# Modulation of layer 0 computed in the shadow of its own load, the rest moved into the merge

**Trace summary.** The page is one execution under the profiler, slowest core; times in us unless marked ns, Lnnn a source line. Parts: engine busy times, 40 slices in busy tenths (PEclk is TensorE's granted clock), DMA queues, the critical chain, the costliest instruction groups (busy, mean ns, idle before and its releaser), DMA issues.

```text
span 1744.7 us, 28313 instructions; the slowest of 8 cores (1738.5 to 1744.7 us)
## 1 busy us (share of the span) xinstructions
PE 1560.9 (89%) x8769; PEld 777.6 (45%) x8928; DVE 901.4 (52%) x1650; ACT 694.6 (40%) x1591; POOL 287.9 (17%) x343
## 2 busy tenths in 40 slices
PE   2349999999887999999985899999988999999996
PEld 1124444555543444444443444445554444444443
DVE  0186665566642344444488765556664344444455
ACT  0283442666731222222287334156673322222244
POOL 2000000133401110100053000013341101000035
PEclk8559999999998999999997899999998999999999
DMA  9980131200198515503295213030006505053055
GB/s 141 204 175 2 26 52 15 35 1 2 29 132 108 61 19 68 61 1 50 59 243 178 43 26 52 1 49 1 1 3 96 61 1 61 1 61 50 1 201 198
DMA packets 104804, 112.01 MB, mean 64 GB/s; under 512 B 8842, under 2 KB 93322, under 8 KB 104656
## 3 DMA queue, kind: packets, MB, share of 16 engines
q0 software_dynamic: 84528, 61.18, 27.4%
q1 hardware_dynamic: 20132, 49.02, 8.6%
HBM read 151.59 MB, written 19.78 MB: 98 GB/s over the span
## 4 chain that ended last, share of the span: by engine, by line
PE 77%; DVE 7%; issue 5%; ACT 4%; DMA 4%; another core or an unknown queue 1%; POOL 1%; DVEq 0%; ACTq 0%; POOLq 0%
PE bank L348 70%; DMA arena<-ada_w 4%; PE bank L579 2%; DVE arena L1052 1%; DVE arena L967 1%; PE bank L556 1%; PE bank L558 1%; DVE arena L971 1%; PE bank L564 1%; ACT arena L678 1%; PE bank L593 1%; PE bank L639 1%; ACT arena L738 1%; DVE arena L1231 0%
## 5 line engine op out<-in xcount | busy, mean ns | idle before, releaser
L348 PE MATMUL bank<-arena 128*128 128x512 bf16 (+2 forms) x7137 | 1405.7, 354 | 63.4 <-DMA arena<-ada_w 45.5
L348 PEld LDWEIGHTS bank<-arena 128*128 128x128 bf16 (+2 forms) x7296 | 638.8, 99 | 784.8 <-issue 110.5
L1196 DVE TENSOR_TENSOR arena<-bank,arena 128x512 f32<-128x512 f32 (+1 forms) x240 | 142.9, 599 | 317.2 <-PE bank L348 311.5
L856 ACT ACTIVATE arena<-bank 128x512 f32<-128x512 f32 (+1 forms) x240 | 125.2, 523 | 440.0 <-DVE arena L1203 215.8
L1312 POOL TENSOR_SCALAR arena<-arena 128x256 bf16<-128x256 f32 x120 | 110.0, 932 | 43.8 <-DVE arena L1152 43.8
L1364 POOL TENSOR_TENSOR arena<-arena 128x1024 f32<-128x1024 f32 (+1 forms) x34 | 80.0, 2352 | 153.4 <-DVE arena L1236 131.2
L1096 DVE TENSOR_TENSOR arena<-arena,bank 128x512 bf16<-128x512 bf16 (+1 forms) x80 | 46.1, 594 | 81.1 <-ACT bank L762 81.1
L762 ACT ACTIVATE bank<-bank 128x512 f32<-128x512 f32 (+1 forms) x80 | 39.5, 508 | 100.1 <-PE bank L348 100.1
L423 PE MATMUL bank<-arena 128*128 128x128 bf16 (+1 forms) x272 | 28.6, 270 | 56.2 <-ACT arena L694 48.7
L1287 POOL DMA_DIRECT2D arena<-w_in x22 | 19.4, 886 | 345.1 <-PE bank L348 212.7
L1170 DVE SCALAR_TENSOR_TENSOR arena<-bank,arena 128x256 bf16<-128x256 f32 (+1 forms) x136 | 56.4, 478 | 29.9 <-ACT arena L817 27.0
(11 more groups left out here) (124 smaller groups left out, 1287.7 us busy)
## 6 DMA issues: line engine op xcount, KB each, us to landing
arena<-w_in POOLq DMA_DIRECT2D x22, 1024.0 KB, 18.0
arena<-xin SPq DMA_DIRECT2D x32, 512.0 KB, 12.7
arena<-ada_w POOLq DMA_DIRECT2D x12, 1024.0 KB, 26.5
arena<-w_in POOLq DMA_DIRECT2D x24, 512.0 KB, 14.9
x1s<-arena SPq DMA_DIRECT2D x16, 512.0 KB, 13.3
arena<-x1s SPq DMA_DIRECT2D x16, 512.0 KB, 5.8
y<-arena SPq DMA_DIRECT2D x16, 512.0 KB, 4.0
arena<-w_oc POOLq DMA_DIRECT2D x8, 512.0 KB, 8.9
```

Source lines behind the costliest of these rows:

```text
L348: ins = pe.matmul(out, lhsT=lhs(k), rhs=rhs(k), start=(k == 0), stop=(k == n - 1))
L856: act.activation(out=gsg[i][:, 0:Wd], in_=banks[bank("M.g", l, dm, bi, i)][:, 0:Wd], func=AF.Sigmoid).then_inc(*ev("act_M", "M.sig", l, dm ...
L1196: dve.tensor_tensor(out=t_, in0=p, in1=gsg[i][:, 0:Wd], op=ALU.mult).then_inc(*ev("dve_M", "M.mul", l, dm, bi, i))
```

**Old kernel.**

| what | before |
|---|---|
| profiled execution: time, span | 1746.22 us, 1744.7 us (8 cores: 1738.5 to 1744.7) |
| busy share of PE, DVE, ACT, POOL | 89%, 52%, 40%, 17% |
| granted TensorE clock in the mean, this core | 0.946 |
| PE waited for the load of ada_w | 45.5 us, 8 times |
| queue of the casting loads (q0): MB, share of the span | 61.18, 27.4% |
| queue of the plain loads and stores (q1): MB, share of the span | 49.02, 8.6% |
| PE busy, 80 to 100 us; granted clock | 6.71 us; 0.50 |
| DVE busy, 100 to 120 us | 18.32 us |
| PE busy, 160 to 180 us; granted clock | 19.89 us; 1.00 |

**Reference program.**

```python
def mixer_layer(x, c, pool_hist, gla_state, pos0, lp):
    ...
    shift, scale, gate = ada_modulation(c, ada_w, ada_b)  # silu(c) @ w + b, w is 1024 x 3072
    h = rmsnorm(x, pre_g) * (1.0 + scale) + shift
    z = h @ w_in                                          # 1024 x 8720
    a, g_a, u, v_b, g_b, q, k, v_c, g_c, z_lr, g_m = split_cols(z)
    y_a, new_hist = pool_mixer(a, pool_hist, pos0, pool_w, pool_scale)      # branch A
    y_a = y_a * jax.nn.silu(g_a)
    y_b, v_rows = sgu_mixer(u, v_b, sgu_g, sgu_w, sgu_b)                    # branch B
    y_b = y_b * jax.nn.silu(g_b)
    ...
    o, new_state = gla_scan(...)                                            # branch C
    y_c = rmsnorm(o, gla_g).reshape(B, T, D_CV) * jax.nn.silu(g_c)
    gm = jax.nn.sigmoid(g_m)
    m = (gm[..., :D_MODEL] * (y_a @ w_oa) + gm[..., D_MODEL:2 * D_MODEL] * (y_b @ w_ob)
         + gm[..., 2 * D_MODEL:] * (y_c @ w_oc))                            # the merge
    out = m @ w_out
    x = x + gate * rmsnorm(out, post_g)                                     # the output stage
    return x, new_hist, new_state, v_rows
```

**Patch.** Layer 0's shift and scale (columns 0 to 2047 of ada_w) are no longer loaded as four bf16 column groups but as eight fp32 pieces of 128 rows of the contraction, 1 MB each, by the plain queue, and multiplied in fp32 into four banks at once. Ahead of them the same queue loads the first eight tiles of x; these are squared, scaled, transposed and copied raw into hT meanwhile, and modulated there by eight operations per block of 512 rows once shift and scale are known. The other nine tiles follow the same way inside stage A of layer 0, whose blocks now come in the order 0, 1, 2, 4, 3. The bias and the two norm weights are loaded as rows of 128 and turned into columns by one transpose per layer. The gate of layer 0 and all of layer 1's modulation (8 column groups, still bf16) are computed after the eight steps of layer 0's merge, one group each, through one 8 KB slot, with the weight block as the stationary operand and the two columns of silu(c) as the moving one, so that columns come out directly. Of the vb, u, gb, zl and q loads of layer 0, issued before ahead of stage A, vb is now issued at its step 1 and the others at its step 8.

```diff
--- before.py
+++ after.py
@@ -77,31 +77,31 @@
     def w(l, name, off, size, *after):
         plan.append((l, name, off, size, after))
-    for c in range(6):
-        w(0, ("ada", c), c * K8, K8)
-    w(0, "a", 0 * K8, K8, ("ada.full", 0, 0))
-    w(0, "ga", 1 * K8, K8, ("ada.full", 0, 1))
-    w(0, "vb", 2 * K8, K8, ("ada.full", 0, 2))
-    w(0, "u", 3 * K8, K8, ("ada.full", 0, 3))
-    w(0, "gb", 4 * K8, K8, ("ada.full", 0, 4))
+    w(0, "a", 0 * K8, K8, ("adaw", 4))
+    w(0, "ga", 1 * K8, K8)
+    w(0, "vb", 2 * K8, K8)
+    w(0, "u", 3 * K8, K8)
+    w(0, "gb", 4 * K8, K8)
     w(0, "zl", 6 * K8, 2048, ("zeros",))
-    w(0, "q", 5 * K8, K8, ("ada.full", 0, 5))
+    w(0, "q", 5 * K8, K8)
     w(0, "k", 0 * K8, K8, ("A.full.a", 0, 19))
     w(0, "vc", 1 * K8, 2 * K8, ("A.full.g", 0, 19), ("B.full.v", 0, 16))
     w(0, ("gc", 0), 3 * K8, K8, ("B.full.u", 0, 19))
     w(0, ("gc", 1), 4 * K8, K8, ("B.full.g", 0, 19))
-    w(1, ("ada", 0), 5 * K8, K8, ("C.full.q", 0, 19))
-    w(1, ("ada", 1), 0 * K8, K8, ("C.full.k", 0, 19))
-    w(1, ("ada", 2), 1 * K8, K8, ("C.full.v", 0, 16, 1))
-    w(1, ("ada", 3), 2 * K8, K8, ("C.full.v", 0, 16, 1))
-    w(1, ("ada", 4), 5 * K8, K8, ("ada.full", 1, 0))
-    w(1, ("ada", 5), 0 * K8, K8, ("ada.full", 1, 1))
-    w(0, ("m", 0), 0, 20480, ("ada.full", 1, 5), ("ada.full", 1, 2), ("ada.full", 1, 3))
-    w(0, ("m", 1), 20480, 20480, ("ada.full", 1, 3), ("G.full", 0, 0, 19), ("G.full", 0, 1, 19))
+    w(0, ("m", 0), 0, 20480, ("C.full.k", 0, 19), ("C.full.v", 0, 16, 1))
+    w(0, ("m", 1), 20480, 20480, ("C.full.v", 0, 16, 1), ("G.full", 0, 0, 19), ("G.full", 0, 1, 19))
+    w(0, ("ada", 4), -1, K8, ("C.full.y", 0, 16), ("C.sq", 0, 16, 3))
+    w(0, ("ada", 5), -1, K8, ("adac.full", 0))
     w(0, ("m", 2), 0, 20480, ("M.full.p", 0, 1, 4, 2))
-    w(1, "a", 5 * K8, K8, ("ada.full", 1, 4))
+    w(1, ("ada", 0), -1, K8, ("adac.full", 1))
+    w(1, ("ada", 1), -1, K8, ("adac.full", 2))
+    w(1, "a", 5 * K8, K8, ("C.full.q", 0, 19))
     w(0, ("m", 3), 20480, 20480, ("M.full.p", 0, 3, 4, 2))
+    w(1, ("ada", 2), -1, K8, ("adac.full", 3))
+    w(1, ("ada", 3), -1, K8, ("adac.full", 4))
     w(0, "wout", 0, 2 * K8, ("M.full.p", 0, 5, 4, 2))
+    w(1, ("ada", 4), -1, K8, ("adac.full", 5))
+    w(1, ("ada", 5), -1, K8, ("adac.full", 6))
     w(1, "zl", 6 * K8, 2048, ("C.full.z", 0, 4))
     w(1, "ga", 2 * K8, K8, ("M.full.p", 0, 7, 4, 2))
     w(1, "vb", 3 * K8, K8, ("M.full.p", 0, 7, 4, 2))
...
@@ -356,7 +357,11 @@
                         yield step, s, step - s
                 yield step, None, None
-        P0_L0 = (6, 5, 4, 3, 2, 0)
+
+        XSEQ = (0, 1, 2, 3, 4, 5, 6, 7, 8, 9, 10, 11, 16, 12, 13, 14, 15)
+        XLATE = (8, 9, 10, 11, 16, 12, 13, 14, 15)
+
+        ADAC = ((0, 4), (0, 5), (1, 0), (1, 1), (1, 2), (1, 3), (1, 4), (1, 5))
         OSTG = (10, 9, 8, 7, 6, 5, 4, 3, 2, 0)
         NU = 20
@@ -370,7 +375,7 @@
             return buf[bi % 2][:, :, j * 128:j * 128 + TILES[t][1]]
-        AORD = (0, 4, 1, 2, 3)
+        AORD = (0, 1, 2, 4, 3)
...
@@ -393,25 +403,58 @@
                 ins = pe.transpose(out=banks[b][:, g * 128:(g + 1) * 128], in_=stgs[l][:, g, :], identity=ident_f)
             ins.then_inc(*ev("pe_setup", "WT.full", l))
-        def pe_ada(pe, l):
+        def pe_x0(pe, t):
+
+            c0, R = TILES[t]
+            pe.wait_ge(*at("P0.xn", 0, t))
+            b = fill(pe, "main", ("tp", 0, t), ("P0.raw", 0, t))
+            pv = pbf(b).rearrange("p (k t) -> p k t", t=128)
+            for k in range(8):
+                ins = pe.transpose(out=pv[:, k, 0:R], in_=xnb0[xslot(t)][0:R, k * 128:(k + 1) * 128],
+                                   identity=ident_b[0:R, 0:R])
+            ins.then_inc(*ev("pe_P0", "P0.full", 0, t))
+
+        def pe_head(pe):
+
+            pe.wait_ge(*at("identb"))
             pe.wait_ge(*at("scT"))
-            for cg in range(6):
-                pe.wait_ge(*at("w", l, ("ada", cg)))
-                b = fill(pe, "main", ("ada", l, cg), ("ada.add", l, cg))
-                wv = W[l, ("ada", cg)]
-                mm8(pe, banks[b][0:2, :], lambda k: scT[:, k, :], lambda k: wv[:, k, :]).then_inc(
-                    *ev("pe_ada", "ada.full", l, cg))
-                if cg == 3:
-                    pe_cols(pe, l, 0, 16, ("ada.pre", l))
-            pe_cols(pe, l, 16, 24, ("ada.post", l))
-
-        def pe_cols(pe, l, j0, j1, ready):
-            pe.wait_ge(*at(*ready))
-            b = fill(pe, "main", ("cols", l, j0), ("modc", l, j0))
-            for j in range(j0, j1):
-                ins = pe.transpose(out=banks[b][:, 2 * j:2 * j + 2], in_=mods[l][0:2, j * 128:(j + 1) * 128],
+            for t in range(4):
+                pe_x0(pe, t)
+            ab = [fill(pe, "main", ("ada", 0, cg), ("ada.row", cg)) for cg in range(4)]
+            for c in range(8):
+                pe.wait_ge(*at("adaw", c))
+                for cg in range(4):
+                    ins = pe.matmul(banks[ab[cg]][0:2, :], lhsT=scTf[:, c, :], rhs=adach[c % 4][:, cg * 512:(cg + 1) * 512],
+                                    start=(c == 0), stop=(c == 7))
+                    if c == 7:
+                        ins.then_inc(*ev("pe_ada", "ada.full", 0, cg))
+                if c < 7:
+                    ins.then_inc(*ev("pe_ada", "ada.mm", c))
+                if c < 4:
+                    pe_x0(pe, 4 + c)
+            pe.wait_ge(*at("ada.row", 1))
+            pe.wait_ge(*at("ada.row", 3))
+            b = fill(pe, "main", ("cols",), ("modc", 0, 0))
+            for j in range(16):
+                ins = pe.transpose(out=banks[b][:, 2 * j:2 * j + 2], in_=modr[0:2, j * 128:(j + 1) * 128],
                                    identity=ident_f[0:2, 0:2])
-            ins.then_inc(*ev("pe_ada", "cols.full", l, j0))
+            ins.then_inc(*ev("pe_ada", "cols.full"))
+
+        def pe_late(pe, it):
+
+            for t in {5: (8, 9, 10, 11), 8: (16, 12, 13, 14), 9: (15,)}.get(it, ()):
+                pe_x0(pe, t)
+
+        def pe_adac(pe, i):
+
+            l, cg = ADAC[i]
+            pe.wait_ge(*at("w", l, ("ada", cg)))
+            wv = W[l, ("ada", cg)]
+            b = fill(pe, "main", ("adac", i), ("adac.add", i))
+            for j in range(4):
+                ins = mm8(pe, banks[b][:, 2 * j:2 * j + 2], lambda k: wv[:, k, j * 128:(j + 1) * 128],
+                          lambda k: scT[:, k, :])
+            ins.then_inc(*ev("pe_ada", "adac.full", i))
         def pe_tp(pe, l, t):
...
@@ -451,6 +494,8 @@
                     b = fill(pe, "main", ("A.g", l, it), ("A.silu", l, it))
                     mm8(pe, banks[b][:, 0:Wd], lambda k: wg[:, k, gs], lambda k: hT[:, k, c0:c0 + Wd]).then_inc(
                         *ev("pe_A", "A.full.g", l, it))
+                    if l == 0:
+                        pe_late(pe, it)
                 elif it < 18:
                     pe_A_y(pe, l, it)
@@ -481,6 +526,8 @@
                     *ev("pe_B", "B.full.v", l, t))
                 if t in (0, 1):
                     pe_A_y(pe, l, 18 + t)
+                if t == 2 and l == 0:
+                    pe_small(pe, 0)
             pe.wait_ge(*at("WT", l))
             pe.wait_ge(*at("w", l, "u"))
             pe.wait_ge(*at("w", l, "gb"))
...
@@ -621,6 +667,8 @@
                         mm8(pe, banks[b][:, 0:Wd], lambda k: wo[:, KOFF[i] + k, ds],
                             lambda k: ycat[:, KOFF[i] + k, c0:c0 + Wd], KN[i]).then_inc(
                             *ev("pe_M", "M.full.p", l, dm, bi, i))
+                if l == 0:
+                    pe_adac(pe, dm)
         def pe_O(pe, l):
             wo = W[l, "wout"]
...
@@ -664,6 +708,57 @@
         def act_setup(act):
             act.wait_ge(*at("crow"))
             act.activation(out=crow, in_=crow, func=AF.Silu).then_inc(*ev("act_setup", "crow.silu"))
+            act.wait_ge(*at("ones"))
+
+        def act_x0_sq(act, t):
+            R = TILES[t][1]
+            act.wait_ge(*at("x", 0, t))
+            if XSEQ.index(t) >= 1:
+                act.wait_ge(*at("P0.sq", 0, XSEQ[XSEQ.index(t) - 1]))
+            act.activation(out=junk0[0:R, :], in_=xt[XSEQ.index(t) % 8][0:R, :], func=AF.Square,
+                           accum_out=ssx[0:R, t:t + 1]).then_inc(*ev("act_P0", "P0.sq", 0, t))
+
+        def act_x0_rstd(act, t0, t1, R):
+
+            act.wait_ge(*at("P0.sq", 0, max(range(t0, t1), key=XSEQ.index)))
+            act.activation(out=rsx[0:R, t0:t1], in_=ssx[0:R, t0:t1], func=AF.Ln, bias=epsc[0:R, :], scale=1.0 / D).then_inc(
+                *ev("act_P0", "P0.ln", 0, t0))
+            act.wait_ge(*at("P0.ln", 0, t0))
+            act.activation(out=rsx[0:R, t0:t1], in_=rsx[0:R, t0:t1], func=AF.Exp, scale=-0.5).then_inc(
+                *ev("act_P0", "P0.rstd", 0, t0))
+            for t in range(t0, t1):
+                table[("P0.rstd", 0, t)] = table[("P0.rstd", 0, t0)]
+
+        def act_x0_raw(act, t):
+
+            c0, R = TILES[t]
+            act.wait_ge(*at("P0.full", 0, t))
```

(201 more changed lines are left out.)

34 lines of the change are left out of this document (2 added, 32 removed).

**Estimate beforehand.** Bound taken: the head's chain of waits through ada_w, before which layer 0's branch A cannot start. Sum 1747 - 55 (head) + 7 + 6 (stage A) - 9 (merge) = 1696 us; predicted 1697, range 1681 to 1714.

**Outcome.** Run time went down by 3.5%.

The changed kernel took 1686.1 us, the median of four runs beside a kernel before at 1746.5 us; the ratio is 0.9647, 95% interval 0.9629 to 0.9666. The profiled execution took 1685.3 us with a span of 1683.6 us on its slowest core, and the mean granted clock of that core rose from 0.946 to 0.973. Medians are over all runs and ratios over undisturbed ones: one of the four, at 1929.1 us, had four cores at a lower clock and is left out of the ratio.

What follows compares the result with a forecast made beforehand.

Steps and rivals of the forecast that it cites:

- the first projection of stage A starts at 73 us: Head: branch A should start at 65 to 85 us, taken as 73, a gain of 55 us.
- the work on x beside the load of ada_w: Head: x loads come first, with squares, rstd and transposes done during the ada_w load; part of the 55 us gain.
- 19 to 38 us of fp32 matmuls: Head, TensorE: 32 fp32 matmuls of 512 columns, at least 0.51 us each, twice 0.59 at the low clock, paced by the pieces.
- stage A gives 13 us back: Layer 0's stage A: nine tiles' transposes, 7 to 8 us, and about 6 us of waits move into it.
- the waits: Stage A: some 16 us of VectorE work moves there, more than its idle time, for about 6 us.
- The merge and layer 1 give 9 us net: Layer 1's modulation, holding TensorE about 25 us, goes; 256 two-column matmuls in the merge cost 9 to 27, taken as 16.
- the modulation in one operation: Head: two blocks of one-pass modulation stay behind the ada_w load; the first counted with copies and transposes, about 7 us.

**Why the prediction was right, and for partly wrong reasons.**

The main cause of the 61 us is two pieces of modulation that no longer stand in TensorE's way. Layer 1's modulation no longer stops TensorE between the halves of branch C's gates: put back there as it was, it costs about 27 us by the ratios to the kernel before (0.9800 against 0.9647, give or take 6 us) and 22 by the traces (branch C 26.3 us longer, the merge 4.0 shorter). And layer 0's modulation of x takes one operation per 128 channels of 512 rows instead of two slow ones per tile: with all 17 tiles modulated ahead of stage A, the old two operations made the kernel 21.8 us slower than the new ones (1710.2 against 1688.4 us), and stage B's first statistics 22.8 us later. Together they are 45 to 49 of 61 us, if the parts add up; the second was measured with all tiles ahead of stage A, and not in the changed kernel itself. Putting nine of the tiles off into stage A is worth about 3 us or nothing (0.9666 against 0.9647, overlapping intervals; stage B's first statistics come at 167.6 and 167.4 us).

The rest is about 10 us by the ratios (0.0353 less 0.0153, 0.0124 and 0.0019, times 1747), give or take 7, and 12.6 us by the traces (stage B's first statistics at 203.0 us before and at 190.4 in the run with two operations and all tiles ahead). The likely cause, argued and not shown, is the shorter wait ahead of the first modulation: it started at 83.6 us before and at 63.2 in that run. Which part of this comes from fewer bytes ahead of it, from x no longer waiting for the fourth column group, from the later issue of the vb, u, gb, zl and q loads, or from the order of stage A's blocks, was not taken apart.

Point by point:

- Predicted: the first projection of stage A starts at 73 us, 55 us earlier, because x is worked on beside the load of ada_w and only two blocks of a one-pass modulation stay behind it. It started at 67.6 instead of 127.6 us, 60 earlier, and the first product behind the projections (the pooling product) at 83.4 instead of 136.8, 53.4 earlier. The size held; of its two reasons the second did, and the first, the work on x beside the load of ada_w, fell. With x loaded behind the pieces of ada_w and worked on only after shift and scale, the kernel took 1685.9 us, ratio 0.9622 (0.9605 to 0.9640), and the pooling product came 5.9 us sooner. In that run x was still worked on beside other loads, so overlap as such was not tested. In the changed kernel the modulated first block releases the first projection, and TensorE then stands 4.3 us for stage A's second weight, until 75.4 us.
- Predicted: 19 to 38 us of fp32 matmuls, paced by the load. They took 31.1 us, inside the range by luck. The profile has two records for an fp32 matmul of 512 columns (64 records for 32 matmuls), so one costs 0.97 us of busy time and not 0.51: the count was misread by half. The upper bound doubled the price for the lower clock, but the granted clock was 1.00 up to 60 us. Nor did the load alone set the pace: TensorE was busy for 29.5 of the 30 us from 30 to 60 us. With the pieces cast to bf16 by another queue the matmuls took 10.3 us and the first projection came at 63.1 us, but the ratio stayed at 0.9650, as TensorE then waited for loads until 80.9 us. The Trainium skill, "FP8 and Floating Point Precision", section "TensorE Precision Notes", has true fp32 as four passes through the array; 31.1 against 10.3 us for the same 32 products is a factor of 3, with part of the bf16 ones at a lower granted clock (0.80 at 40 to 50 us).
- Predicted: stage A gives 13 us back, 7 to 8 of transposes and 6 of waits. It gave 17.8. The transposes were right (64 full and 8 short ones took 7.1 us inside it), but the waits were undersized: TensorE stood for VectorE's scaled tiles (3.1 us at the longest) and ran at a granted clock of 0.66 to 0.83 after such holes, where stage A before ran at 1.00 from 159 us on. Yet nothing was lost by it: with all tiles done ahead, the first pooling product comes 19.5 us later and stage A is 19.3 us shorter.
- Predicted: the merge and layer 1 give 9 us net, 25 gained and 16 paid. This is the term that was mis-sized most: 22 us net are 13 more than forecast, against a distance of 11 us from 1697 to 1686; stage A's 5 us and the head's 2 the other way, and 3.5 us in stages that had no term, make up most of the difference. 28.4 us were gained in branch C, and the merge grew by only 6.4, because the 256 two-column matmuls took 7.5 us, 0.029 us each, below the 0.037 us of the 64-column ones that was taken as the lower bound; the transposes' 0.107 us, the upper bound, is no neighbour of theirs. By the Trainium skill, "TensorE: Matmul & The Clock Gate", section "Wait — 56ns, not 53.3ns?", matmuls never start closer than about 25 ns, however narrow; the 29 ns here agree.
- Not priced: the modulation in one operation. The prediction named it and counted one block of it inside 7 us behind the last piece (6.1 us measured), but never set its price beside the old one, and so did not see that it was one of the two main causes. A 128x512 block in bf16 takes 0.41 us, so 512 rows take 3.3 us; the old way took 4 times 2.45, or 9.8 us. The Trainium skill, "VectorE: DVE Perf Modes", section "The perf-mode tier table (the rule you actually need)", puts tensor_scalar on bf16 in SBUF in the fastest mode and tensor_tensor with PSUM or fp32 in the slowest. The trace agrees: from 64 to 512 columns the new operation grows by about 0.12 us, and the old one takes 1.225 us for 1024 columns.

That narrow matmuls alone win back only the smaller part is shown by the run that had them at the old place: 17 us slower than the changed kernel (0.9745), with TensorE waiting 12.6 us for ada_w there. The form is worth about 10 us by the ratios (0.9800 against 0.9745), and probably less: between the start of branch C and the merge it shows 3.0 us on the slowest cores and 5.6 in the mean of eight. The slowest core of the run with the old form lost another 6 us in stages B and C of layer 1, where the two kernels do the same and most cores show no such loss.

**What to carry to other kernels.**

Move small dependent work, such as a conditioning vector, to where its loads have a long stage to hide in, before making it cheaper: the cheap form at the exposed place just waited for the same loads. When a serial stage feeds TensorE, price its elementwise operations per row by operand type and place; one bf16 operation with two per-partition scalars replaced two that cost three times as much together. And test a head by its order: here, with the DMA engines full throughout, moving the work on x from beside one load to beside the next changed nothing (0.9622 against 0.9647), while cheaper operations behind the loads paid 21.8 us.

**What the runs showed of the hardware that was not expected.**

- A matmul of two columns with a fresh 128x128 weight block costs 0.029 us of TensorE's busy time (7.5 us for 256), with the granted clock at 1.00 through the whole merge.
- An fp32 matmul of 512 columns leaves two records of 0.59 us each in the median (64 records for 32 matmuls, 31.1 us busy); counting records as matmuls halves its price.
- 8 MB of fp32 read plainly or cast to bf16 on the way opened stage A at nearly the same time (83.4 and 80.9 us to the first pooling product) when the DMA engines were full: the plain version moved 232 GB/s over the first 80 us, the cast one 192 GB/s, counted as written.
